# A transformer block's weight stream on eight cores: two projections moved forward and taken unsplit, half of the later modulation products moved to VectorE

## The edit

- k1 and v1 follow k0 directly, ahead of qa and qb, and leave the split blocks: each is eight plain fp32 products of `ukey` (the 128 key tokens of u, summed from its two parts by GpSimd) with the landed item. Their 16 row conversions on ScalarE and VectorE are gone.
- Modulation items 8 to 15 are cut by input rows and not by columns, accumulate in one bank, and are copied and turned once. Items 16 to 23 are scaled and added up on VectorE (`late_sum`), spread over the stream from qa to the end of mv1; four products with ones and one turn close them.
- k0 stays in PSUM: its squares and its normalization read PSUM, and the copy `K0` is gone; its sums use banks 6 and 7. The mLSTM normalizer `nq` is a row of 512 columns, turned by four small products. In g1 and g2 the token tile t = 1 covers queries from 16 on.
- The first modulation items are prepared two ahead of their mk row, and VectorE takes u's parts ahead of the second weight row. Places at 56, 64 and 72 come free after k0; that at 136.125 after the late sums.

```diff
 NFF = FF // (2 * PN)
 for _j in range(NFF):
     BLOCKS[f"f{_j}"] = ("w_ff1", (2 * _j * PN, (2 * _j + 1) * PN), DC)
-SPLIT_BLOCKS = ("mkq", "k0", "k1", "v1")
+SPLIT_BLOCKS = ("mkq", "k0")
 VALUES = ("v0", "mv0", "mv1")
-ORDER = """mkq mkq mkq mkq k0 k0 qa qa qa qa qb qb qb qb k1 v1 k1 v1 v2 v2 mo mo mo mo ga ga ga ga gb v0 v0 gb
+ORDER = """mkq mkq mkq mkq k0 k0 k1 v1 k1 v1 qa qa qa qa qb qb qb qb v2 v2 mo mo mo mo ga ga ga ga gb v0 v0 gb
 mv0 mv0 mv1 mv1 gb at at gb ml ml ml ml ou ou ou ou f0 f0 f0 f0 f1 f1 f1 f1 ff2 ff2 ff2 ff2 f2 f2 f2 f2
 ff2 ff2 ff2 ff2 f3 f3 f3 f3 ff2 ff2 ff2 ff2 ff2 ff2 ff2 ff2""".split()
 NP = len(ORDER)
...
-for _item in ("a mkq a a mkq a a mkq a a mkq a k0 k0 " + "a " * (NA - DC) + " ".join(ORDER[6:])).split():
+for _item in ("""a a mkq a a mkq a a mkq a a mkq a a k0 a a a a k0 a a k1 v1 k1 v1 qa qa qa qa a qb qb qb qb v2 v2 mo mo mo mo
+a a ga ga ga ga gb v0 v0 gb a a mv0 mv0 mv1 mv1 gb at a a a """ + " ".join(ORDER[nth("at", 1):])).split():
     _kind = "a" if _item == "a" else "w"
     STREAM.append((_kind, sum(k == _kind for k, _ in STREAM)))
 POS = {s: n for n, s in enumerate(STREAM)}
...
 def ada_panel(a):
-    return max(a - 1, 0) // 2 if a < DC else END["mkq"] + 1 + (a - DC) // (2 * PK)
-
-
-def ada_read(a):
-
-    return a + 1 if a < DC else DC + 1 + (a - DC) // DC
+    if a < NF:
+        return max(a - 2, 0) // 2
+    if a < NB:
+        return END["mkq"] + 1 + max(a - NF - 2, 0) // PK
+    return nth("qb", 1) if a == NB else nth("mo", 0) if a < NB + 3 else nth("gb", 0) if a < NB + 5 else nth("mv0", 0)
 LATE = [(152.125, 0, "sums", END["k0"]),
         (120, END["k0"], "conv", nth("v2", 0)),
         (128.0625, nth("qa", 2), "silu", nth("mo", -1)),
-        (136.125, END["k0"], "ada", NP + 2),
-        (56, END["v1"], "v1", NP + 2), (64, END["v1"], "v1", NP + 2), (72, END["v1"], "v1", NP + 2),
-        (144.125, nth("mo", 0), "scores", nth("gb", 1)), (152.125, nth("v2", 1), "k1_turn", nth("gb", 1)),
+        (56, END["k0"], "k0", NP + 2), (64, END["k0"], "k0", NP + 2), (72, END["k0"], "k0", NP + 2),
+        (144.125, nth("mo", 0), "scores", nth("gb", 1)), (152.125, nth("qb", 2), "k0_norm", nth("gb", 1)),
         (128.0625, nth("gb", 0), "g0", NP + 2), (80, END["v0"], "v0", NP + 2),
         (96, nth("mv0", 0), "g2", NP + 2), (104, nth("mv0", 0), "g2", NP + 2), (112, nth("mv0", 0), "g2", NP + 2),
         (144.125, nth("mv0", 0), "nq", NP + 2), (152.125, nth("mv0", 0), "nq", NP + 2),
-        (88, END["mv1"], "mv1", NP + 2), (120, END["mv1"], "mv1", NP + 2)]
+        (88, END["mv1"], "mv1", NP + 2), (120, END["mv1"], "mv1", NP + 2), (136.125, nth("at", 0), "ada", NP + 2)]
...
             def late_columns(g):
-                dve.wait_ge(ada_turned, DC * (g + 2))
+                dve.wait_ge(ada_turned, NF + g + 1)
                 c = slice(16 * (g + 1), 16 * (g + 2))
-                return V.tensor_tensor(adac[:, c], ps[:, 6, AW:AW + 16], cols[:, K_BADA + c.start:K_BADA + c.stop],
-                                       ALU.add)
+                b = cols[:, K_BADA + c.start:K_BADA + c.stop]
+                return V.tensor_tensor(adac[:, c].rearrange("p (g c) -> p g c", c=4), late_turned,
+                                       b.rearrange("p (g c) -> p g c", c=4), ALU.add)
+
+            def late_sum(a):
+
+                item_landed(dve, POS["a", a])
+                src, k = wraw[PLACE[POS["a", a]]][:], a - NB
+                if k == 0:
+                    dve.wait_ge(ada_turned, NF + 1)
+                    V.tensor_scalar(acc[:], src, sc[:, 0:1], None, ALU.mult).then_inc(ada_accumulated, 1)
+                else:
+                    dve.wait_ge(ada_accumulated, k)
+                    V.scalar_tensor_tensor(out=acc[:], in0=src, scalar=sc[:, k:k + 1], in1=acc[:], op0=ALU.mult,
+                                           op1=ALU.add).then_inc(ada_accumulated, 1)
...
             first_copy(0)
+            u_chunk(0)
+            first_copy(1)
             low("mk", 0)
+            u_rest(0)
             low("mq", 0)
-            u_chunk(0)
-            u_rest(0)
             for d in range(1, DC):
-                first_copy(d)
+                u_chunk(d)
+                if d + 1 < DC:
+                    first_copy(d + 1)
                 low("mk", d)
-                u_chunk(d)
+                u_rest(d)
                 low("mq", d)
-                u_rest(d)
...
+            block_done(act, "k0")
+            for h in range(2):
+                square_k0(h)
+            act.wait_ge(ada_rows, NB)
+            A.copy(late_row, ps[:, 6, :]).then_inc(ada_copied, 1)
+            for h in range(2, AH):
+                square_k0(h)
...
-            square_heads(0, "qa")
-            for d in range(PK):
-                high("k1", d)
...
+            dve.wait_ge(k1_rstd, 1)
+            V.tensor_tensor(k1s[:], ps[:, BANKS["k1"], :].rearrange("p (h d) -> p h d", d=DH),
+                            ss1.unsqueeze(2).to_broadcast([P, AH, DH]), ALU.mult).then_inc(k1_scaled, 1)
...
+            late_sum(NB)
+            copy_block("qa")
+            dve.wait_ge(e_columns, 1)
             for h in range(AH):
                 dve.wait_ge(k0_rstd, h + 1)
-                dve.wait_ge(k0_copied, h + 1)
-                V.scalar_tensor_tensor(out=K0[:, h, :], in0=K0[:, h, :], scalar=kgain, in1=sqk[:, h, :],
+                V.scalar_tensor_tensor(out=K0[:, h, :], in0=ps[:, h, :], scalar=kgain, in1=sqk[:, h, :],
                                        op0=ALU.mult, op1=ALU.mult).then_inc(k0_normed, 1)
             copy_block("qb")
-            for d in range(PK):
-                low("v1", d)
             dve.wait_ge(head_rstd, 1)
             V.scalar_tensor_tensor(out=qn[:, 0:2].rearrange("p n h i -> p (n h i)"),
                                    in0=qf[:].rearrange("p h i -> p (h i)"), scalar=qgs,
                                    in1=qs[:].rearrange("p h i -> p (h i)"), op0=ALU.mult,
                                    op1=ALU.mult).then_inc(head_normed, 1)
-            for b in ("k1", "v1"):
-                for d in range(PK, DC):
-                    low(b, d)
...
+            copy_block("v2")
             dve.wait_ge(head_rstd, 2)
...
             for j in range(TT):
                 V.tensor_tensor(Z[:, j], ps[:, 7, :].rearrange("p (h i) -> p h i", i=OWN),
                                 eT[:, j, :].unsqueeze(2).to_broadcast([P, MLH, OWN]), ALU.add).then_inc(z_added, 1)
+            late_sum(NB + 1)
+            late_sum(NB + 2)
             dve.wait_ge(turned, TURN["v2"] + 1)
             V.tensor_copy(V2[:], ps[0:OWN, 7, :]).then_inc(turn_read, 1)
...
             V.tensor_copy(pT1[:], ps[:, 3, 0:256].rearrange("p (a q) -> p a q", q=P))
             V.tensor_copy(pT2[:], ps[0:OWN, 3, 256:512].rearrange("p (a q) -> p a q", q=P)).then_inc(pT_ready, 1)
             copy_block("ga")
+            late_sum(NB + 3)
+            late_sum(NB + 4)
             def g_copy(n):
...
                 dve.wait_ge(z_exp, j + 1)
                 V.tensor_tensor(Z[:, j], ps[:, j, :].rearrange("p (h i) -> p h i", i=OWN), Z[:, j],
                                 ALU.mult).then_inc(w_raw, 1)
-            taken_back(dve, "k1_turn")
+            taken_back(dve, "k0_norm")
             for j in range(TT):
                 dve.wait_ge(w_rounded, j + 1)
                 V.tensor_tensor(W_lo[:, j], Z[:, j], W_hi[:, j].bitcast(F32), ALU.subtract).then_inc(mweights_ready, 1)
+            for a in range(NB + 5, NA):
+                late_sum(a)
             g_copy(1)
             g_copy(2)
...
                 dve.wait_ge(turn_read, TURN["mo"] + 1)
                 V.tensor_tensor(hg[:, half], hg[:, half], mosig[:, half], ALU.mult).then_inc(h_gated, 1)
+            dve.wait_ge(ada_summed, 1)
+            V.tensor_copy(late_row, ps[:, 6, :]).then_inc(ada_copied, 1)
             norm(0)
+            link(late_columns(1))
+            V.scalar_tensor_tensor(out=a2, in0=adac[:, 32:40], scalar=1.0, in1=cols[:, K_N2:K_N2 + DC], op0=ALU.add,
+                                   op1=ALU.mult).then_inc(ada_columns, 1)
             norm(1)
             h_gate(0)
             copy_block("at")
...
-            def ada_product(a):
+            def first_product(a):
                 item_landed(pe, POS["a", a])
-                if a >= 1 and ada_read(a - 1) != ada_read(a):
-                    pe.wait_ge(ada_columns, ada_read(a - 1))
+                if a >= 1:
+                    pe.wait_ge(ada_copied, a)
                 q = PLACE[POS["a", a]]
                 for k in range(DC):
                     g = k % 4
...
                                     start=k < 4, stop=k >= 4)
                 last.then_inc(ada_rows, 1)
-            def ada_turn(a):
+            def first_turn(a):
                 pe.wait_ge(ada_copied, a + 1)
-                c = AW + AC * (a % DC)
+                if a >= 1:
+                    pe.wait_ge(ada_columns, a)
+                else:
+                    pe.wait_ge(x_rstd, 1)
```

(200 more changed lines are left out.)

100 lines of the change are left out of this document (45 added, 55 removed).

## What the kernel has to compute

```python
ada = jax.nn.silu(c) @ w_ada[l] + b_ada[l]          # (1, 1024) @ (1024, 6144)
shift1, scale1, gate1, shift2, scale2, gate2 = [t[:, None, :] for t in jnp.split(ada, 6, axis=-1)]

u = _rms_norm(x, norm1_g[l]) * (1 + scale1) + shift1
proj = u @ w_in[l]                                  # 512 x 1024 @ the input projection, split below
aq, ak, av, mq, mk, mv, mo, mi, mf, gates = jnp.split(proj, split_points, axis=-1)
aq, ak = RMS norm of each of 12 heads; 3 dilation groups of 4 heads: windows and dilations
         (128, 1), (512, 4), (2048, 16); keys k0 v0, k1 v1, k2 v2 are those of groups 0, 1, 2
y_att = merged attention @ w_att_out[l]
qk = silu(causal_conv([mq, mk]));  h = mLSTM(mq, mk, mv, i, f);  y_ml = (norm(h) * sigmoid(mo)) @ w_ml_out[l]
y = (sigmoid(g_A) * y_att + sigmoid(g_B) * y_ml) @ w_out[l]
x = x + gate1 * y
u2 = _rms_norm(x, norm2_g[l]) * (1 + scale2) + shift2
x = x + gate2 * (jnp.square(jax.nn.relu(u2 @ w_ff1[l])) @ w_ff2[l])
```

## The kernel as it stood

| | before |
|---|---|
| time, median of 2 runs | 386.13 us (384.6 to 387.66) |
| profiled execution: time, span of its slowest core | 386.73 us, 385.0 us |
| spans of the eight cores | 370.6 to 385.0 us |
| busy share of TensorE, VectorE, ScalarE | 88%, 36%, 25% |
| stream queue | 111.65 MB, 85.2% of 16 engines' span |

### Its profile

How to read it: one execution, slowest core, us unless ns; L and a number is a source line. 1 busy time by engine, 2 the same in 40 slices (tenths; PEclk the granted TensorE clock), 3 DMA queues, 4 the chain that set the end, 5 groups by cost and what they waited for, 6 DMA issues and landing times.

```text
span 385.0 us, 4889 instructions; the slowest of 8 cores (370.6 to 385.0 us)
## 1 busy us (share of the span) xinstructions
PE 338.2 (88%) x2047; PEld 203.5 (53%) x2047; DVE 137.4 (36%) x265; ACT 97.0 (25%) x190; POOL 7.6 (2%) x13
## 2 busy tenths in 40 slices
PE   3569999999999959559998999999988749999973
PEld 0137878877767513546832598789823313333320
DVE  3243656399291421725726215011131241100102
ACT  1541233081111613726422304010423010100000
POOL 0100000200000000000020000000000000000000
PEclk9986999999999999968999999799899958999998
DMA  7999945899999996389999999941999999999990
GB/s 211 305 336 338 346 159 156 265 285 313 319 319 335 344 343 237 109 250 312 343 344 349 338 344 343 338 208 53 318 328 312 346 348 343 345 339 347 359 382 31
DMA packets 16938, 113.01 MB, mean 294 GB/s; under 512 B 2151, under 2 KB 2663, under 8 KB 3604
## 3 DMA queue, kind: packets, MB, share of 16 engines
q1 hardware_dynamic: 15840, 111.65, 85.2%
q10 hardware_dynamic: 1076, 1.04, 1.3%
HBM read 112.36 MB, written 0.33 MB: 293 GB/s over the span
## 4 chain that ended last, share of the span: by engine, by line
PE 69%; DMA 18%; DVE 5%; ACT 4%; issue 2%; ACTq 0%
DMA wraw<-in_stream 17%; PE ps L1275 16%; PE ps L1227 11%; PE ps L1229 9%; PE ps L1228 9%; PE ps L1211 6%; PE ps L1305 2%; PE ps L1220 2%; PE ps L1422 1%; DVE wparts L845 1%; PE ps L1316 1%; DMA oh<-in_oh 1%; PE ps L1333 1%; PE ps L1328 1%; PE ps L1485 1%
## 5 line engine op out<-in xcount | busy, mean ns | idle before, releaser
L1275 PE MATMUL ps<-wraw,ust 128*64 128x512 f32 x160 | 37.8, 598 | 4.4 <-DMA wraw<-in_stream 4.4
L1227 PE MATMUL ps<-uhi,wparts 128*128 128x512 f32 (+1 forms) x96 | 38.8, 404 | 3.0 <-issue 3.0
L908 DVE COPY ybuf<-ps 128x512 f32<-128x512 f32 x14 | 9.7, 691 | 71.9 <-PE ps L1275 70.5
L1229 PE MATMUL ps<-uhi,wparts 128*128 128x512 f32 (+1 forms) x96 | 35.2, 367 | 0.0
L1228 PE MATMUL ps<-ulo,wparts 128*128 128x512 f32 (+1 forms) x96 | 35.1, 366 | 0.0
L845 DVE TENSOR_TENSOR wparts<-wraw,wparts 128x512 fp32r<-128x512 f32 x40 | 25.8, 685 | 24.8 <-ACT wparts L626 24.8
L1275 PE MATMUL ps<-wraw,u 128*64 128x512 f32 x128 | 31.2, 644 | 1.7 <-issue 1.7
L1275 PE MATMUL ps<-wraw,hdn 128*64 128x512 f32 x128 | 29.7, 598 | 2.6 <-DMA wraw<-in_stream 2.6
L1211 PE MATMUL ps<-wraw,screp 128*32 128x256 f32 x384 | 26.6, 395 | 0.4 <-DVE adac L899 0.4
L626 ACT CAST wparts<-wraw 128x512 fp32r<-128x512 f32 x40 | 22.0, 613 | 18.7 <-DMA wraw<-in_stream 13.5
L1227 PEld LDWEIGHTS ps<-uhi,wparts 128*128 128x128 f32 x96 | 18.8, 196 | 14.5 <-issue 12.1
(11 more groups left out here) (267 smaller groups left out, 510.2 us busy)
## 6 DMA issues: line engine op xcount, KB each, us to landing
wraw<-in_stream SPq DMA_DIRECT2D x104, 1024.0 KB, 19.4
xT<-in_xT SPq DMA_DIRECT2D x4, 512.0 KB, 8.7
stage<-toeplitz_rows ACTq DMA_DIRECT2D x2, 256.0 KB, 8.3
out_own<-xown SPq DMA_DIRECT2D x1, 256.0 KB, 3.0
cst<-in_cst SPq DMA_DIRECT2D x1, 230.0 KB, 5.3
oh<-in_oh ACTq DMA_DIRECT2D x1, 181.6 KB
stage<-toeplitz_rows ACTq DMA_DIRECT2D x2, 64.0 KB, 15.6
toeplitz_rows<-frow ACTq DMA_DIRECT2D x1, 65.5 KB
```

What stands on the lines that cost most here:

```text
L908: V.tensor_copy(ybuf[:, e % 2, :], ps[:, BANKS[b], :]).then_inc(y_copied, 1)
L1227: T.matmul(o, ah, bh, start=start, stop=False)
L1229: return T.matmul(o, al, bh, start=False, stop=stop)
L1275: last = T.matmul(ps[side * OWN:(side + 1) * OWN, BANKS[b], :], st[:, row if k0 is None else k0 + k, :], wraw[q][:, c0:c0 + PN], start=row ...
```

## Measured

The edit saved 4.9% of the run time.

| | before | after |
|---|---|---|
| median time | 386.58 us (10 runs) | 367.16 us (11 runs) |
| ratio | | 0.9511, 95% interval 0.9479 to 0.9544 |
| profiled execution: time, span of its slowest core | 386.73, 385.0 us | 367.14, 365.4 us |
| TensorE, VectorE, ScalarE busy | 338.2, 137.4, 97.0 us | 316.3, 145.4, 80.7 us |
| stream queue | 111.65 MB, 85.2% | 111.65 MB, 91.5% |

The kernel is 4.9% faster.

The account below looks back on a forecast made before the run. The weight stream bounds the kernel: transfer time plus queue standstill. Recovering 12.4, 3.4 and most of 9.0 us gives 24.8 at most; one or two kept back for VectorE sums and new waits: 386.1 - 24 = 362 us, range 353 to 375.

Parts of the forecast that it names:

- The end is set by the stream: At the kernel's end, the weight stream sets the time: the chain closes on a 31.10 us stretch in which queued items land.
- The wait for the split of k1 and v1 goes, and 12.4 us of queue time from 150 to 172 us with it: From 150 to 172 us, 8 us of TensorE's wait go, longer products add 3 us, and the queue recovers 12.4 us.
- TensorE's load beside k0 is the brake there, so taking modulation products away speeds the stream up: Beside k0, TensorE was busy 48.64 us, 25 on modulation products and turns; about 16 us less after the change.
- The 13.2 us of the first stage stay: In the first stage, the queue's 13.2 us of lost time at 345 GB/s were to remain, giving no gain.
- The 3.4 us beside k0 come back: In the stage beside k0, the queue was to recover the 3.4 us it had lost.
- Most of the 9.0 us from 260 to 285 us come back, since the consumer is earlier everywhere: From 260 to 285 us, most of the queue's 9.0 us lost were to return, TensorE reaching later products some 20 us earlier.
- Sums on VectorE that wait for their items, as the way to the slower side: Eight in-order VectorE sums, 22 us, come onto the path and the stream loses its gain: about 395 us; slower, chance 0.03.

## Review

### Why the prediction was right in its sum and wrong in three of its terms

The forecast was 362 us, with a range of 353 to 375; the kernel took 367.16 us against 386.58. The main cause of the gain is that the weight stream loses less time: 21.6 us less up to 345 us, each stage's rate taken against a full rate of 345 GB/s, with the same 111.65 MB. The largest single part is that k1 and v1 are no longer split. With that alone put into the kernel before, cores with a granted clock of 0.95 or more spanned 366.8 us in the mean against 376.5, about 10 us less, and with eight modulation products cut down as well the kernel took 372.3 us against 383.8. The rest is not taken apart as fully: the smaller edits (k0 kept in PSUM, the mLSTM normalizer as a row, fewer columns in two of the sums over tokens) had no run of their own.

- **The end is set by the stream.** Right. The chain of waits still ends on the queue, 32.64 us of it. TensorE reached the feed-forward part 26.1 us earlier and the last wait on the stream began 20.1 us earlier; the rest was given back to the stream.
- **The wait for the split of k1 and v1 goes, and 12.4 us of queue time from 150 to 172 us with it.** Right. The stream runs there at 340 GB/s against 150, and at 341 with k1 and v1 unsplit alone. A plain fp32 product took 0.90 us against three fp32r passes at 0.24 us, as forecast. The Trainium skill, "FP8 and Floating Point Precision", section "TensorE Precision Notes", says that true FP32 takes four passes through the array; 0.90 us against 0.24 us for one fp32r pass agrees with that roughly. The longer products cost nothing that can be seen beside the wait that went: with k1 and v1 unsplit alone TensorE was busy 22 of 22 us there, against 13.78.
- **TensorE's load beside k0 is the brake there, so taking modulation products away speeds the stream up.** This step failed as it was put, for the kernel before. With the split kept, cutting down eight products there, about 12 us of work, left it at 384.4 us against 383.8. With the unsplit panels as well, TensorE only waited 11.6 us for items instead of 4.0 (each on one core), since all sixteen modulation items had to land ahead of qa. In the changed kernel, where only eight of these items come ahead of k1, the step holds for added work: about 14 us of products added beside k0 cost 11.6 us. That the move of the products pays only together with the move of their items down the stream is the reading that fits both; the two moved together, or the items alone, were not run by themselves.
- **The 13.2 us of the first stage stay.** This term missed: they fell to 4.1, the stream rising from 259 to 318 GB/s from 24 to 77 us. The prediction had counted nothing for the edits there. With the order of the first 22 stream items put back to that of before, the rate stayed at 311 GB/s, so it does not come from the order. Two things are left. In the kernel before TensorE ran at the lower of its clocks, 1.2 GHz, for about 10 us from 26 us on, and in the changed kernel it did not. And the first products and turns run further ahead. From 24 to 77 us the kernels with the old first products ran at 259 to 275 GB/s in cores with a granted clock of 0.90 and at 283 to 301 in cores with 1.00; those with the new ones ran at 316 to 334 with 1.00. By these rates some 5 to 6 of the 9.1 us go with the clock and 3 to 4 with the earlier products, which is an estimate; neither was changed by itself.
- **The 3.4 us beside k0 come back.** This term missed the other way: 11.5 us were lost. Even the 3.4 were hardly a standstill to be won back, as the queue's share was 0.98 there. Four modulation items now lie between k0's two items; ScalarE, in order, waits for the second to convert rows 4 to 7 ahead of copying mk out of the banks that k0 writes, and TensorE stands 7.35 us. With the copies placed first the kernel took 357.2 us, by the ratios 7.9 us less; with the old early order, where the item lands in time, 360.9 us, 6.8 less. This wait is more than the 5 us between forecast and result, but the gain of the first stage stood against it.
- **Most of the 9.0 us from 260 to 285 us come back, since the consumer is earlier everywhere.** They did (0.4 left), but 3.7 us were lost from 186 to 230 us, where 0.1 was lost before, and 2.5 from 230 to 260 us, where it was 4.3. Some 4 of these 6.2 us are slower transfers and not waits, since the queue was busy 0.96 and 0.99 of the time. The unsplit panels alone did not bring the 9.0 us back (12.8 us lost from 230 to 285 us, against 13.3), so it takes other parts of the change; which ones is open.
- **Sums on VectorE that wait for their items, as the way to the slower side.** It did not come. The eight sums took 18 us (seven at 2.34 to 2.55 us, one at 1.28), and VectorE stood 0.5 us ahead of the seven, 0.2 of it for an item. TensorE's list of waits has none on them. No run took the sums away, so that they cost nothing is read from the trace alone.

That the sum came near is luck in part: the first stage gave 9.1 us that were not counted, and the stretch beside k0 came out 11.5 us worse than forecast.

### What to carry to other kernels

Where a stream fills fixed places in one order, work taken from the engine that was busy beside it may be worth nothing, as the 12 us here, if the items behind that work cannot land earlier: look at moving the items as well as the work. When an item is pushed back in the stream, look down the in-order list of every engine that waits for it. What stands behind that wait, here four copies of 0.5 us, is pushed back with it; moving them ahead of it took 7.9 us off the time. And compare the granted clock of the stages before a faster stage is put down to the edit.

### What the runs showed of the hardware that was not expected

A scaled add on VectorE over 2048 fp32 columns took 2.35 us, less than the 3.0 us that four of 512 columns at 0.75 us would take, and a scale of 2048 columns with one input took 1.28 us. From 186 to 260 us the changed kernel's queue was busy 0.96 to 0.99 of its time but moved only 316 GB/s, where other stages at 0.99 moved 328 to 341; what slowed the packets there is open.

Between 24 and 44 us TensorE spent about 10 us at the lower clock on ten of the 32 cores of the four kernels with the old first products, on the slowest core of the kernel before among them. In the four kernels with the new ones no core spent more than about 3.5 us there.
